# Four reorderings in a two-layer diffusion backbone: final norm in halves, attention's beginning, input copies, spread inputs

### Which function is being tuned?

```python
def attend(q_nope, q_rope, k_nope, k_rope, v):
    s = jnp.einsum('bqhd,bkhd->bhqk', q_nope, k_nope, ...) + jnp.einsum('bqhr,bkr->bhqk', q_rope, k_rope, ...)
    p = jax.nn.softmax(s * ATTN_SCALE, axis=-1).astype(v.dtype)
    return jnp.einsum('bhqk,bkhd->bqhd', p, v)

def s5_discretize(a_re, a_im, log_step, b_re, b_im):
    a = lax.complex(a_re, a_im)
    dt = jnp.exp(log_step)[..., None]
    a_bar = jnp.exp(dt * a)
    b_bar = ((a_bar - 1.0) / a)[..., None] * b        # "input weights", then tables of a_bar^j b_bar
    return a_bar, b_bar

def reference(x, c, ctx, ...):
    xc = ctx
    for l in range(DEPTH):
        ...
        x, xc = hybrid_layer(x, xc, ada_lat, ada_ctx, lp, update_ctx=(l < DEPTH - 1))  # attention, Fourier, S5, MLP
    return rms_norm(x, final_norm)
```

### Which lines change?

The final norm's diagonal and its spread are made in two halves of 256 tokens, each half with a bank of its own; the first row is scaled half by half, the other seven whole, from both banks. At the beginning of attention an exponential of one constant column is put behind the first query's copy on ScalarE, and the first unit's division stands ahead of the second unit's maximum. In the second layer the first query is rotated and split ahead of the second half of the keys, and the first scores no longer wait for that half. In the first layer the copies of the first two input tiles stand ahead of the input weights. The spread inputs of the second layer stand behind its last input table (MLP step 32) and no longer ahead of its first output table (step 38).

```diff
+        last_rstd = ps[:, norm_pair((DEPTH, 1)), :].rearrange("p (h c) -> p h c", h=2)[:, :, 0:256]
...
+        def pe_last_spread(pe):
+
+            for h in range(2):
+                pe.wait_ge(last_diag.sem, last_diag.at(h))
+                pe.matmul(last_rstd[:, h, :], ones[:, :], diag[:, h * 256:h * 256 + 256], start=True, stop=True).then_inc(
+                    last_spread.sem, last_spread.mark(h))
...
                     pe.wait_ge(kr_split.sem, kr_split.at((l, 4)))
+                    if l == 0:
+                        pe.wait_ge(k_lo.sem, k_lo.at((l, 0, 1)))
+                    scores(0)
                     pe.wait_ge(k_lo.sem, k_lo.at((l, 0, 1)))
-                    scores(0)
                     project_v(0, VALUES_PAIR[l])
...
-            pe_norm(pe, (l + 1, 1), n)
+            if l + 1 < DEPTH:
+                pe_norm(pe, (l + 1, 1), n)
+            else:
+                pe_sums(pe, (DEPTH, 1), n)
+                pe_last_spread(pe)
...
                 elif what == "key":
                     act.wait_ge(os_ready.sem, os_ready.at((l, 2)))
-                    for j in range(2):
+                    for j in range(2 - l):
                         copy_keys(0, j, p)
                 elif what == "query":
                     copy_query(0, k, p)
+                    if k == 0:
+                        act.activation(sm[:, 3:4], eps_col[:, 0:1], ACT.Exp)
+                    if l and k == 0:
+                        copy_keys(0, 1, TURN[order.index(("key", 0)) % 4])
...
                 inverses(dve, 0)
+                for i in range(2):
+                    inputs(i)
                 input_weights(dve, 0)
-                for i in range(3):
-                    inputs(i)
+                inputs(2)
                 table_rows(dve, 0)
...
-            for j in range(2):
-                low_keys(0, j, TURN[order.index(("key", 0)) % 4])
+            keys_pair = TURN[order.index(("key", 0)) % 4]
+            low_keys(0, 0, keys_pair)
+            if l == 0:
+                low_keys(0, 1, keys_pair)
+            else:
+                rotate_query(0, 0, pairs[0])
+                low_query(0, 0, pairs[0])
+                low_keys(0, 1, keys_pair)
             dve.wait_ge(kr_split.sem, kr_split.at((l, 4)))
             dve.tensor_copy(kkl[1][64:128, :], kkl[0][64:128, :].bitcast(F32)).then_inc(
                 kr_split.sem, kr_split.mark((l, "low")))
-            rotate_query(0, 0, pairs[0])
-            low_query(0, 0, pairs[0])
+            if l == 0:
+                rotate_query(0, 0, pairs[0])
+                low_query(0, 0, pairs[0])
             rotate_query(0, 1, pairs[1])
...
+                def normalise(u):
                     dve.wait_ge(exp_ready.sem, exp_ready.at((l, h2, u)))
...
+                maximum(0)
+                if h2 == 0:
+                    low_query(0, 1, pairs[1])
+                    normalise(0)
+                maximum(1)
+                for u in range(len(units)):
+                    if u or h2:
+                        normalise(u)
                     if u + 2 < len(units):
                         maximum(u + 2)
...
                         if t == MLP_IN - 2 + 2 * c:
                             input_tables(dve, 1, c)
+                            if c == S5_PARTS - 1:
+                                spread_inputs(dve, 1)
                         if t == MLP_OUT - 2 + 2 * c:
-                            if c == 0:
-                                spread_inputs(dve, 1)
                             output_tables(dve, 1, c)
...
-            invert(dve, (DEPTH, 1), LAT)
-            dve.wait_ge(rstd_spread.sem, rstd_spread.at((DEPTH, 1)))
-            for k in range(KD):
-                dve.scalar_tensor_tensor(xo[:, k, :], x[:, k, 0:LAT], fnorm[:, k:k + 1],
-                                                            ps[:, norm_pair((DEPTH, 1)), 0:LAT], ALU.mult, ALU.mult).then_inc(
-                                                                fin_ready.sem, fin_ready.mark(k))
+            key = (DEPTH, 1)
+            dve.wait_ge(rms_ready.sem, rms_ready.at(key))
+            dve.reciprocal(root[:, 0:LAT // 64], root[:, 0:LAT // 64]).then_inc(rstd_ready.sem, rstd_ready.mark(key))
+            dve.wait_ge(rstd_ready.sem, rstd_ready.at(key))
+            for h in range(2):
+                shape = [P, 2, P]
+                dve.tensor_tensor(diag[:, h * 256:h * 256 + 256].rearrange("p (b t) -> p b t", t=P),
+                                  ident[:, :].unsqueeze(1).to_broadcast(shape),
+                                  root[:, 4 * h:4 * h + 4:2].unsqueeze(2).to_broadcast(shape), ALU.mult).then_inc(
+                                      last_diag.sem, last_diag.mark(h))
+            for h in range(2):
+                dve.wait_ge(last_spread.sem, last_spread.at(h))
+                ins = dve.scalar_tensor_tensor(xo[:, 0, h * 256:h * 256 + 256], x[:, 0, h * 256:h * 256 + 256], fnorm[:, 0:1],
+                                               last_rstd[:, h, :], ALU.mult, ALU.mult)
+            ins.then_inc(fin_ready.sem, fin_ready.mark(0))
+            for k in range(1, KD):
+                dve.scalar_tensor_tensor(xo[:, k, :].rearrange("p (h c) -> p h c", h=2),
+                                         x[:, k, 0:LAT].rearrange("p (h c) -> p h c", h=2), fnorm[:, k:k + 1],
+                                         last_rstd, ALU.mult, ALU.mult).then_inc(fin_ready.sem, fin_ready.mark(k))
```

More of the change, by code:

```diff
@@ L455, in build @@
         fin_ready = signal("fin_ready")
+        last_diag = signal("last_diag")
+        last_spread = signal("last_spread")
         out_stored = signal("out_stored")
@@ L2173, in dve_layer @@
                     dve.wait_ge(rsum_ready.sem, rsum_ready.at((l, h2, u)))
-                    a = 0 if b < 4 else 512
+                    a = 0 if units[u][1] < 4 else 512
                     dve.tensor_scalar(pr[:, u % 3, a:TOK], pr[:, u % 3, a:TOK], rsm[:, c:c + 1],
                                                        None, ALU.mult).then_inc(p_ready.sem, p_ready.mark((l, h2, u)))
+                maximum(0)
[6 more added lines that the diff above has]
+                        normalise(u)
                     if u + 2 < len(units):
```

### Where does the old version spend its time?

One profiled execution on the slowest core, in us unless ns is written; L12 is line 12 of the kernel. 1 busy time (PEld: TensorE's weight loads), 2 busy tenths in 40 slices (PEclk: granted clock), 3 DMA queues, 4 the chain that ended last, 5 costly groups with the idle time before them and its releaser, 6 DMA issues.

```text
span 2157.9 us, 30618 instructions
## 1 busy us (share of the span) xinstructions
PE 2119.6 (98%) x12520; PEld 1894.0 (88%) x12520; DVE 1221.3 (57%) x1863; ACT 509.5 (24%) x820; POOL 902.7 (42%) x492
## 2 busy tenths in 40 slices
PE   6999999999999999999999999999999999999998
PEld 5999999867899999999999999888777787888886
DVE  6998991555663546364565433694266757263353
ACT  4115121454301320110201111322265213010010
POOL 2531442200243453444444443445411466766662
PEclk9999999999999999999999999999999999999999
DMA  7373355232554332122223255545410552322331
GB/s 285 105 150 103 111 181 155 99 122 99 222 178 155 113 119 97 61 69 92 85 83 105 97 197 192 120 154 191 129 37 23 196 189 93 106 94 95 98 98 68
DMA packets 105390, 267.80 MB, mean 124 GB/s; under 512 B 22650, under 2 KB 42490, under 8 KB 103470
## 3 DMA queue, kind: packets, MB, share of 16 engines
q1 hardware_dynamic: 68928, 190.87, 26.0%
q10 hardware_dynamic: 36334, 75.07, 10.7%
HBM read 227.56 MB, written 37.88 MB: 123 GB/s over the span
## 4 chain that ended last, share of the span: by engine, by line
PE 94%; DVE 4%; ACT 1%; issue 1%; DMA 0%; DVEq 0%; ACTq 0%
PE ps L484 72%; PE ps L1118 3%; PE ps L992 2%; PE ps L1132 2%; PE ps L1168 2%; PE ps L625 2%; PE ps L493 2%; PE ps L1018 1%; PE ps L1030 1%; PE ps L1065 1%; PE ps L499 1%; PE ps L838 1%; PE ps L981 1%; PE ps L715 1%; PE ps L1033 0%
## 5 line engine op out<-in xcount | busy, mean ns | idle before, releaser
L1370 POOL TENSOR_SCALAR whi<-raw 128x1024 fp32r<-128x1024 f32 x244 | 272.6, 1117 | 1202.8 <-PE ps L484 645.1
L1373 POOL TENSOR_TENSOR wlo<-raw,whi 128x1024 fp32r<-128x1024 f32 x244 | 630.6, 2584 | 20.4
L484 PE MATMUL ps<-hh,whi 128*128 128x384 f32 (+1 forms) x1544 | 458.8, 353 | 1.7 <-DVE zs L1931 1.3
L484 PE MATMUL ps<-hl,whi 128*128 128x384 f32 (+1 forms) x1544 | 455.8, 351 | 0.0
L484 PE MATMUL ps<-hh,wlo 128*128 128x384 f32 (+1 forms) x1544 | 455.7, 351 | 0.0
L484 PEld LDWEIGHTS ps<-hh,whi 128*128 128x128 f32 x1544 | 280.8, 188 | 22.6 <-DVE zs L1931 1.7
L484 PEld LDWEIGHTS ps<-hl,whi 128*128 128x128 f32 x1544 | 282.3, 188 | 18.5 <-issue 0.2
L484 PEld LDWEIGHTS ps<-hh,wlo 128*128 128x128 f32 x1544 | 282.1, 188 | 18.5
L2240 DVE SCALAR_TENSOR_TENSOR x<-ps,ada,x 128x384 f32<-128x384 f32 (+1 forms) x160 | 80.4, 546 | 332.9 <-PE ps L484 332.8
L484 PE MATMUL ps<-midh,whi 128*128 128x384 f32 (+1 forms) x768 | 231.7, 355 | 1.8 <-DVE midl L2270 1.8
L484 PE MATMUL ps<-midl,whi 128*128 128x384 f32 (+1 forms) x768 | 229.9, 353 | 0.0
(11 more groups left out here) (274 smaller groups left out, 2961.3 us busy)
## 6 DMA issues: line engine op xcount, KB each, us to landing
raw<-in_w_main SPq DMA_DIRECT2D x244, 512.0 KB, 3.3
ada_gap<-in_ada_w SPq DMA_DIRECT2D x40, 512.0 KB, 9.1
ada_mixer<-in_ada_w SPq DMA_DIRECT2D x32, 512.0 KB, 4.0
g_d<-gt ACTq DMA_DIRECT2D x24, 384.0 KB, 2.4
gl<-g_d ACTq DMA_DIRECT2D x8, 1152.0 KB, 5.6
ada_first<-in_ada_w SPq DMA_DIRECT2D x16, 512.0 KB, 14.5
cout_d<-cz SPq DMA_DIRECT2D x12, 512.0 KB, 5.0
cout<-cout_d ACTq DMA_DIRECT2D x6, 1024.0 KB, 8.3
```

The source lines that it names most:

```text
L484: ins = pe.matmul(bank(p, h, a, b), ww[:, w % W_SLOTS, kw * P:(kw + 1) * P], xx[:, kx, a:b], start=(first and i == 0 and j == 0), stop=(la ...
L1370: pool.tensor_scalar(whi[:, u, :], raw[:, u % 2, :], 1.0, 0.0, ALU.mult, ALU.add).then_inc(w_split.sem, 1)
L1373: pool.tensor_tensor(wlo[:, u, :], raw[:, u % 2, :], whi[:, u, :].bitcast(F32), ALU.subtract).then_inc(w_split.sem, 1)
```

### How fast was the old version?

| what | before |
|---|---|
| median of 3 runs | 2161.02 us |
| the profiled execution: own time / span | 2159.75 us / 2157.9 us |
| TensorE matmul busy | 2119.6 us (98%) |
| VectorE / ScalarE / GpSimd busy | 1221.3 (57%) / 509.5 (24%) / 902.7 us (42%) |
| chain that ended last | PE 94%, DVE 4%, ACT 1%, issue 1% |
| first layer's input weights on VectorE (L2307) | from 58.18 to 67.34 us of the span |
| second layer's spread inputs on VectorE (L2422 to L2424) | from 1075.53 to 1077.94 us |

### Faster or slower?

The edit hardly moved the run time (+0.14%).

The changed kernel takes 2161.91 us (median of 20 runs) against 2159.44 us before (20 runs on the same chips). The ratio is 1.0014, with a 95% interval of 1.0008 to 1.0020. It is slower by 1.7 to 4.3 us: less than 0.2%, but clear of the noise, and above the range forecast (2153.5 to 2159.5 us, likeliest 2156.1 us). The profiled execution of it took 2162.01 us, with a span of 2160.2 us.

The account below looks back on a forecast made before the run. TensorE, busy 98% of the span, was taken to bound the kernel, so only ended TensorE waits count. Gains of 1.5 + 1.9 + 0.5 + 0.4 + 0.6 = 4.9 us gave 2156.1 us, range 2153.5 to 2159.5 us (8 in 10).

Parts of the forecast that it names:

- Copies: First layer's input copies ahead of input weights: TensorE's 1.3 us wait goes, tables 1.5 us later cost nothing; gain 1.5 us.
- Spread inputs: Second layer's MLP: the 1.8 us wait for midl goes as 2.4 us of VectorE spreading moves; gain 1.9 us.
- Attention, first layer: Table load in ScalarE's idle time; 0.7 us wait before transposes goes, next scores wait for second exponential; gain 0.5 us.
- Attention, second layer: The 1.8 us wait for the low query nearly goes, most returns as a wait for late keys; gain 0.4 us.
- Final norm: Half diagonal costs about 0.35 of 0.69 us, first half's scaling runs beside second half's spread; gain 0.6 us.
- The strongest way to a slower time: Second layer's first maximum delayed, softmax pipeline starts 3 us late, other gains eaten: 2162 us; slower had chance 0.05.

### Why was the prediction wrong?

The main cause, shown: the two input copies at the head of VectorE's queue, which made a table of the first layer late, so that TensorE waited 5.07 us for it. With that piece put back alone the changed kernel took 2155.23 us (0.9979 of the kernel before); with that piece as the only change the kernel took 2166.93 us (1.0031). At the head of the queue the copies thus cost about 7 us either way, more than the other three pieces gain together. In the traces 5.3 us of that are the copies' own balance: TensorE gains 1.5 us where it needs the copies and loses 6.8 us at the table and behind it. Another 1.5 us (1.3 us with the copies as the only change) went in a stretch at the lower clock that ended near 33 us, before VectorE reaches the copies at 59.74 us. Both traces with the copies at the head show it and the other three don't; whether the change has to do with it or it is chance stays open.

- *Copies: the wait of 1.3 us goes.* Right: that wait is gone, and TensorE gains 1.5 us (0.77 us behind the kernel before at 60 us, 0.74 us ahead at 69 us), the size forecast.
- *Copies: the tables come some 1.5 us later, which costs nothing because TensorE never waits for them.* This is the step that failed, twice. A list of waits shows what has run out, not how much is left: in the kernel before, the first output table of the first layer's S5 was ready at 122.49 us and TensorE took it at 123.79 us, a slack of 1.3 us that the timeline would have shown. And the lateness didn't stay at 1.5 us. VectorE idled for 1.69 us, then its operations met one more of GpSimd's splits of weight tiles; beside one of 2.70 us an operation of 0.69 us took 2.77 us. That the splits made 5.4 us of 1.7 is read from the traces and was not tried by itself. The table was ready at 127.91 us, 5.4 us later. TensorE waited 5.07 us and then ran for four more microseconds at a granted clock of 0.50, its lower level of 1.2 GHz. From 69 us to 132 us it lost 6.8 us where it had gained 1.5. With the copies in the middle of the input weights, where VectorE needn't idle, both waits were gone and the kernel took 2154.29 us.
- *Spread inputs: 1.9 us.* Right in kind, too small. TensorE went from 4.95 us behind the kernel before to 1.37 us behind, a gain of 3.6 us: the wait of 1.83 us, and behind it a stretch at the lower clock that the forecast left out. In the kernel before the stretches there read as follows (stretch, us, busy us and instructions of TensorE, its weight load, VectorE, ScalarE and GpSimd, granted clock, DMA share, GB/s); after, the clock reads 1.00 in all of them:

```profile
1086.00:1088.00 2.00, 0.17 (x2) 0.10 (x1) 1.81 (x2) 0.00 (x0) 0.00 (x0) 1.00 0.03 12
1088.00:1090.00 2.00, 2.00 (x26) 1.57 (x30) 0.74 (x2) 0.00 (x0) 0.58 (x1) 0.78 0.00 0
1090.00:1091.00 1.00, 1.00 (x21) 0.49 (x13) 1.00 (x3) 0.00 (x0) 0.92 (x2) 0.50 0.00 0
1091.00:1092.00 1.00, 1.00 (x7) 1.00 (x4) 0.97 (x2) 0.36 (x1) 1.00 (x1) 0.50 0.06 16
```

- *Attention, first layer: 0.5 us.* Right: TensorE gains 0.5 to 0.6 us across it, and the wait before the first transposes is gone.
- *Attention, second layer: 0.4 us left over, because the second half of the keys lands behind the table load.* The new wait was foreseen, its size and so the sign were wrong. The wait for the low part of the first query shrank from 1.80 to 0.31 us, but the projection of the values now waits 1.10 us for those keys and the second scores 0.9 us more, where the forecast let less come back than went. TensorE loses 0.5 us. This is read from the traces; the order was not undone by itself.
- *Final norm: 0.6 us.* Right: 0.5 us from the diagonal to the last scaling. In this trace 1.0 us more passes behind the last scaling, but not in every kernel with the same norm (3.70 and 2.71 us).
- *The range.* The strongest way to a slower time was sought in the second layer's attention. The upper end, 2159.5 us, took no account of a consumer with 1.3 us of slack behind 60 us of VectorE work.

Without the copies the sum forecast was 1.9 + 0.5 + 0.4 + 0.6 = 3.4 us; measured, 4.5 us (2.6 to 6.5, by the ratio's interval).

### What carries over to other kernels?

Work that waits for another engine, put at the head of an in-order queue, delays all that stands behind it by the idle time (1.69 us here); put it behind enough independent work that its input is already there. Before delaying a chain, read in the timeline by how much its result beats its consumer: that a result is missing from the list of waits says that its slack is positive, and not how large it is. Count with more than the delay itself where the chain is held up by another engine's periodic work, and count a wait of the bounding engine with the slow stretch that may follow it.

### What did the runs show of the hardware?

A wait of 5.07 us of TensorE was followed by four microseconds of work at the lower clock level, and one of 1.83 us by a fall too, about a microsecond after work had resumed, which about doubled the price of that wait (3.6 us for 1.83). The wait of 1.34 us for the input copies in the kernel before was followed by no fall: the clock reads 1.00 from 66 to 74 us. The same wait can go either way: one of 2.38 us in the changed kernel, which ended at 28.15 us, was followed by 0.50 from 30 to 33 us, and one of 2.37 us at the same place in the kernel before by 1.00 throughout. With the copies in the middle of the input weights the clock fell with no wait ahead, to 0.62 from 724 to 727 us in the first layer's norm, while TensorE was busy from 720 to 728 us without a break. Differences of about 1.5 us between two single traces can come from that.
